# The adaLN columns beyond shift1 and scale1 are multiplied inside the input projection

### What is the reference?

```
mod = silu(c) @ w_mod + b_mod               # w_mod is 2048 x 12288, c has 9 rows
sh1, sc1, g1, sh2, sc2, g2 = split(mod, 6)  # 2048 columns each
u = x * (1 + sc1) + sh1
z = u @ w_in                                # 2048 x 14336, the input projection
...                                         # two convolution branches, their outputs, gates
x = LN1(ALPHA * x + (1 + g1) * m)           # the first use of g1
u2 = x * (1 + sc2) + sh2                    # the first use of sh2, sc2
x = LN2(ALPHA * x + (1 + g2) * PEER(u2))    # g2; PEER gathers 2 x 16 rows for 8 heads and each token
```

### Which lines change?

The modulation stage stops after group 7 (`FIRST`). The 16 groups left (`REST`, numbered r) are multiplied in the input projection, four in each g, one in each of its groups q = 0 to 3: after units 0, 2, 4 and 6, TensorE runs 16 matmuls (`rest_units`: 4 blocks of 128 columns x 4 row blocks) into columns 288 to 415 of the same banks, which the projection leaves free. In the next group, after its unit 5, four small matmuls (`rest_fold`) fold them into columns 416 on. The copy between (`rest_copy`) is ScalarE's for q = 0 and 2 and VectorE's for q = 1 and 3; `rest_add` is VectorE's. The units of `w_mod` are now loaded by GpSimd into `restRing` (4 slots of 512 KB), which lies where `xT` lay: GpSimd first stores the scaled `xT` in memory, waits, and reads it back after the last rest group; `product(2)` waits for that. The register loops of the projection on TensorE, ScalarE and VectorE become written-out code.

```diff
@@ SyncE
-            with sp.Fori(2, NMOD) as c:
+            with sp.Fori(2, FIRST) as c:
                 mod_units(c)
@@ GpSimd
+            pool.wait_ge(x_scaled, 1)
+            pool.dma_start(xScratch, xT[:, :, :].rearrange("p a b -> p (a b)")).then_inc(x_saved, 16)
+            pool.wait_ge(x_saved, 16)
+            def rest_unit(v):
+                col = (FIRST + v // UNITS) * 512
+                k = 2 * (v % UNITS)
+                at_least(pool, rest_pair, (v - MRING) // 2 + 1)
+                pool.dma_start(restRing[:, v % MRING], w_mod_v[:, k:k + 2, col:col + 512])\
+                    .then_inc(rest_in[v % MRING], 16)
+            for g in range(NG):
+                for v in range(MQ * UNITS * g, MQ * UNITS * (g + 1)):
+                    rest_unit(v)
+                pool.wait_ge(tail_ready, g + 1)
...
+            pool.wait_ge(rest_pair, REST * UNITS // 2)
+            pool.wait_ge(mod_folded, NMOD)
+            pool.dma_start(xT[:, :, :].rearrange("p a b -> p (a b)"), xScratch).then_inc(x_back, 16)
@@ TensorE
+            def rest_units(r, p, set_):
+                m = FIRST + r
+                if p == 0:
+                    pe.wait_ge(mod_copied, m if r % MQ == 0 else m - 1)
+                for v in (UNITS * r + 2 * p, UNITS * r + 2 * p + 1):
+                    pe.wait_ge(rest_in[v % MRING], 16 * (v // MRING + 1))
+                for n in range(GC):
+                    for kc in range(4 * p, 4 * p + 4):
+                        at_ = NM * (kc % 4)
+                        slot = (UNITS * r + kc // 2) % MRING
+                        mm = nc.tensor.matmul(ps[at_:at_ + NM, set_ + n, MCOL:MCOL + P], siluC[:, kc, :],
+                                              restRing[:, slot, kc % 2, n * P:(n + 1) * P], ...)
+                mm.then_inc(rest_pair, 1)
...
-            in_group(0, 0)
-            in_group(1, 1)
-            with pe.Fori(1, NIN // 2) as i:
-                in_group(2 * i, 0)
-                in_group(2 * i + 1, 1)
+                    weight_unit(c, c % 2, u)
+                    if q < MQ and u % 2 == 0:
+                        rest_units(MQ * g + q, u // 2, bank_set(c))
+                    if 1 <= q <= MQ and u == 5:
+                        rest_fold(MQ * g + q - 1, bank_set(c))
@@ ScalarE, ahead of the projection
             for k in range(4):
-                mod_copy(FIRST + k, k % 2)
                 act.wait_ge(src_ready, k + 1)
                 split_part(k, ybT)
@@ VectorE, ahead of the projection
             for k in range(4):
                 modulate(k, xT, SH1, SC1)
-                pre_mod(2 * NG + k, k % 2)
                 split_low_part(0, k, ybT)
@@ VectorE, ahead of product 2
+            dve.wait_ge(x_back, 16)
```

More of the change, by code:

```diff
@@ L39 @@
 NMOD = 6 * NG
+FIRST = 2 * NG
+REST = NMOD - FIRST
+MQ = 4
+MRING = 4
+MCOL, FCOL = 288, 416
 NM = 32
@@ L152, in hybrid_step @@
         modZ = at("modZ", M0 + 13824, [P, 2, 512])
+        restRing = at("restRing", 0, [P, MRING, 2, 512])
+        restZ = [at("restZ0", 173568, [P, GC, P]), at("restZ1", 16384, [P, GC, P])]
         xRaw = at("xRaw", 159744, [P, 2, D])
@@ L227, in hybrid_step @@
         raw_in = [sem(f"raw_in{k}") for k in range(RING)]
+        x_saved = sem("x_saved")
+        x_back = sem("x_back")
+        rest_in = [sem(f"rest_in{k}") for k in range(MRING)]
+        rest_pair = sem("rest_pair")
         hi_ready = sem("hi_ready")
@@ L506, in _ @@
             pe.wait_ge(turned_out, 12)
[L507 to L516, removed]
+            for c in range(2, FIRST):
+                mod_group(c, c % 2)
+                if c > 2:
+                    mod_fold(c - 1, (c - 1) % 2)
+            mod_fold(FIRST - 1, 1)
+            pe.wait_ge(mod_out, FIRST)
             def weight_unit(c, par_, u):
@@ L533, in weight_unit @@
                 mm.then_inc(mm_unit, 1)
-            def in_group(c, par_):
+            def rest_units(r, p, set_):
[9 more added lines that the diff above has]
+                        mm = nc.tensor.matmul(ps[at_:at_ + NM, set_ + n, MCOL:MCOL + P], siluC[:, kc, :],
+                                              restRing[:, slot, kc % 2, n * P:(n + 1) * P],
+                                              start=False, stop=(kc >= NCH - 4), skip_group_check=True)
+                mm.then_inc(rest_pair, 1)
@@ new lines, in rest_fold, with in_group @@
+            def rest_fold(r, set_):
+                m = FIRST + r
+                pe.wait_ge(mod_copied, m + 1)
+                pe.wait_ge(mod_out, m if r % MQ == 0 else m - 1)
+                for n in range(GC):
+                    mm = nc.tensor.matmul(ps[:, set_ + n, FCOL:FCOL + NMC], restZ[r % 2][:, n, :], sel[:, :],
+                                          start=False, stop=True, skip_group_check=True)
+                mm.then_inc(mod_folded, 1)
+            def in_group(g, q):
+                c = NQ * g + q
@@ L543, in _ @@
-            in_group(0, 0)
-            in_group(1, 1)
-            with pe.Fori(1, NIN // 2) as i:
-                in_group(2 * i, 0)
-                in_group(2 * i + 1, 1)
+                    weight_unit(c, c % 2, u)
[3 more added lines that the diff above has]
+                        rest_fold(MQ * g + q - 1, bank_set(c))
+            for g in range(NG):
+                for q in range(NQ):
+                    in_group(g, q)
@@ L744, in mod_copy @@
                 nc.scalar.activation(modZ[:, par_, :], ps[:, 4 * par_, :], ACT.Copy).then_inc(mod_copied, 1)
[L747 to L752, removed]
+            for c in range(FIRST):
+                mod_copy(c, c % 2)
             for k in range(4):
-                mod_copy(FIRST + k, k % 2)
                 act.wait_ge(src_ready, k + 1)
@@ L757, in _, with rest_copy @@
             nc.scalar.activation(xT[:, :, :], xT[:, :, :], ACT.Copy, scale=ALPHA).then_inc(x_scaled, 1)
[L758 to L762, removed]
+            act.wait_ge(mod_unit, UNITS * FIRST)
+            def rest_copy(g, q):
+                r = MQ * g + q
+                m = FIRST + r
+                act.wait_ge(mod_copied, m)
+                act.wait_ge(mod_folded, m - 1)
+                nc.scalar.activation(restZ[r % 2][:, :, :], group(NQ * g + q, MCOL, MCOL + P), ACT.Copy)\
+                    .then_inc(mod_copied, 1)
             def evacuate(g, q):
@@ L810, in in_groups @@
                                 cbS[:, :, :, HB:HB + DEC_T], ACT.Copy).then_inc(tail_ready, 1)
-            in_groups(0, True)
-            with act.Fori(1, NG) as g:
-                in_groups(g, False)
+            for g in range(NG):
+                in_groups(g, g == 0)
             keep_conv(NG - 1)
@@ L1070, in _ @@
                      ps[:, bset(g), 8 * HA:8 * (HA + HB)])])
-            with dve.Fori(1, NG) as i:
-                pre_mod(2 * i, 0)
-                pre_mod(2 * i + 1, 1)
+            for c in range(2, FIRST):
+                pre_mod(c, c % 2)
             def tokens4(t):
@@ L1108, in _, with rest_copy, rest_add @@
                 modulate(k, xT, SH1, SC1)
-                pre_mod(2 * NG + k, k % 2)
                 split_low_part(0, k, ybT)
-            with dve.Fori(NG + 2, NMOD // 2) as i:
-                pre_mod(2 * i, 0)
-                pre_mod(2 * i + 1, 1)
+            def rest_copy(g, q):
+                r = MQ * g + q
+                m = FIRST + r
+                dve.wait_ge(mod_copied, m)
+                dve.wait_ge(mod_folded, m - 1)
+                V.tensor_copy(restZ[r % 2][:, :, :], group(NQ * g + q, MCOL, MCOL + P)).then_inc(mod_copied, 1)
+            def rest_add(g, q):
+                c = NQ * g + q
+                m = FIRST + MQ * g + q - 1
+                dve.wait_ge(mod_folded, m + 1)
+                dve.wait_ge(mm_unit, UNITS * (c + 1))
+                dve.wait_ge(psum_free, c + 1)
+                at_ = modT[:, m * GC:(m + 1) * GC, :]
+                V.tensor_tensor(at_, at_, group(c, FCOL, FCOL + NMC), ALU.add).then_inc(mod_out, 1)
             def weights(c, u):
@@ L1235, in _ @@
             dve.wait_ge(x_scaled, 1)
[L1236 to L1239, removed]
+            for g in range(NG):
+                in_groups(g, first=(g == 0), last=(g == NG - 1))
             def weights_ahead(w):
```

18 lines of the change are left out of this document (13 added, 5 removed).

### Where does the old version spend its time?

How to read it: one execution, slowest core, us unless ns; L and a number is a source line. 1 busy time by engine, 2 the same in 40 slices (tenths; PEclk the granted TensorE clock), 3 DMA queues, 4 the chain that set the end, 5 groups by cost and what they waited for, 6 DMA issues and landing times.

```text
span 3027.8 us, 35482 instructions
## 1 busy us (share of the span) xinstructions
PE 2516.6 (83%) x12244; PEld 1670.5 (55%) x12244; DVE 1711.7 (57%) x3143; ACT 656.4 (22%) x916; POOL 560.4 (19%) x604
## 2 busy tenths in 40 slices
PE   4888999999999999997957777777777777777777
PEld 2211799999999899997932222222323222222223
DVE  1010388787979845545485555555565665555541
ACT  0010333333333344336330110001111101111001
POOL 0000000000000000000033333333333343333331
PEclk9899999999999999998979999999999999999999
DMA  6999655555554544453589999999999899999996
GB/s 208 337 387 387 230 159 172 165 162 167 161 172 147 188 157 156 153 174 108 202 321 421 421 417 411 419 411 417 412 386 407 361 422 416 419 417 417 416 422 225
DMA packets 233730, 904.64 MB, mean 299 GB/s; under 512 B 18567, under 2 KB 18567, under 8 KB 158663
## 3 DMA queue, kind: packets, MB, share of 16 engines
q0 software_dynamic: 83840, 607.95, 48.9%
q1 hardware_dynamic: 149805, 295.65, 29.1%
HBM read 899.73 MB, written 5.51 MB: 299 GB/s over the span
## 4 chain that ended last, share of the span: by engine, by line
PE 45%; DMA 35%; DVE 12%; issue 5%; ACT 1%; POOL 0%; SPq 0%; DVEq 0%; POOLq 0%; ACTq 0%
DMA vRing<-in_peer_v,idxV 21%; PE ps L527 12%; PE ps L531 12%; PE ps L529 12%; PE ps L696 7%; DMA modRing<-in_w_mod 7%; DMA uRow<-in_peer_u,idxU 6%; DVE uRow L1494 4%; DVE acc L1159 1%; PE ps L480 1%; PE ps L454 1%; DMA xsRaw<-in_x_sample 1%; DVE wL L1118 1%; DVE onehot L1441 0%; DVE onehot L1444 0%
## 5 line engine op out<-in xcount | busy, mean ns | idle before, releaser
L696 PE MATMUL ps<-vRing,diag 128*128 128x512 f32 x2304 | 1080.3, 615 | 369.4 <-DMA vRing<-in_peer_v,idxV 342.8
L696 PEld LDWEIGHTS ps<-vRing,diag 128*128 128x128 f32 x2304 | 428.3, 195 | 1019.5 <-issue 903.2
L1494 DVE SCALAR_TENSOR_TENSOR uRow<-uRow,ps 128x2048 f32<-128x2048 f32 x288 | 654.9, 2286 | 531.6 <-DMA uRow<-in_peer_u,idxU 517.2
L527 PE MATMUL ps<-actH,wH 128*128 128x288 f32 x2816 | 841.1, 299 | 19.9 <-DVE actL L1097 12.1
L529 PE MATMUL ps<-actL,wH 128*128 128x288 f32 x2816 | 836.2, 297 | 0.0
L531 PE MATMUL ps<-actH,wL 128*128 128x288 f32 x2816 | 833.2, 296 | 0.0
L1118 DVE TENSOR_TENSOR wL<-raw,wH 128x1024 fp32r<-128x1024 f32 x352 | 428.3, 1222 | 321.3 <-ACT wH L738 317.2
L527 PEld LDWEIGHTS ps<-actH,wH 128*128 128x128 f32 x2816 | 532.3, 189 | 24.8 <-issue 19.5
L531 PEld LDWEIGHTS ps<-actH,wL 128*128 128x128 f32 x2816 | 535.2, 190 | 0.0
L529 PEld LDWEIGHTS ps<-actL,wH 128*128 128x128 f32 x2816 | 533.1, 189 | 0.1
L738 ACT ACTIVATE wH<-raw 128x1024 fp32r<-128x1024 f32 x352 | 373.2, 1061 | 656.8 <-PE ps L531 608.6
(11 more groups left out here) (193 smaller groups left out, 807.2 us busy)
## 6 DMA issues: line engine op xcount, KB each, us to landing
raw<-in_w_in SPq DMA_DIRECT2D x224, 512.0 KB, 3.6
modRing<-in_w_mod SPq DMA_DIRECT2D x192, 512.0 KB, 9.5
raw<-in_w_b_out SPq DMA_DIRECT2D x32, 512.0 KB, 3.6
raw<-in_w_a_out SPq DMA_DIRECT2D x32, 512.0 KB, 3.6
raw<-in_w_o SPq DMA_DIRECT2D x32, 512.0 KB, 3.6
raw<-in_w_q SPq DMA_DIRECT2D x32, 512.0 KB, 3.6
uRow<-in_peer_u,idxU POOLq DMA_INDIRECT x288, 16.5
vRing<-in_peer_v,idxV POOLq DMA_INDIRECT x288, 15.3
```

The lines of the kernel that those rows point to most:

```text
L527: nc.tensor.matmul(out, wh, actH[:, kc, :], start=(kc == 0), stop=False, skip_group_check=True)
L696: mm = nc.tensor.matmul(ps[:, 4 + n, :], diag[:, k, :], vRing[:, k % 4, n * 512:(n + 1) * 512], start=(first and k == 0), stop=True, skip_ ...
L1494: V.scalar_tensor_tensor(out=row, in0=row, scalar=1.0, in1=ps[:, 0:4, :].rearrange("p b n -> p (b n)"), op0=ALU.mult, op1=ALU.mult, accum_ ...
```

### How long did it take before?

| | |
|---|---|
| median of 3 runs | 3028.55 us |
| span of the profiled execution | 3027.8 us |
| modulation stage and loads ahead of it, to the first matmul of the projection | 324.4 us |
| input projection, to the first matmul of the next product | 732.5 us |
| the four products and PEER | 1970.9 us |

### What did the forecast say?

DMA bytes were taken to bound the first stage, TensorE the projection. From the profiled 3027.8 us, -152 + 12 + 77 + 16 + 0 = -47 us gave 2980.8, stated as 2981 us; range 2956 to 3016 us, chance 0.73.

### Faster or slower?

The kernel now needs 1.5% less time.

The changed kernel takes 2980.52 us, the median of 4 runs (2979.36 to 2982.00), beside 3029.36 us of the kernel before, now of 4 runs too (3027.43 to 3032.62): a ratio of 0.985 (95% interval 0.983 to 0.986). The forecast was 2981 us. The profiled span went from 3027.8 to 2980.2 us, 47.6 us less; the first matmul of the next product moved from 1056.88 to 1009.17 us, 47.7 us less. So all of the gain lies ahead of that matmul, and what follows it takes 1971 us in both.

What follows compares the result with a forecast made beforehand.

Steps and rivals of the forecast that it cites:

- start of the projection: Input projection's first work on TensorE: at 172.4 us in place of 324.4 us, -152.0 us.
- wait at the start: After TensorE's first projection unit: waits 9.3 us for two `restRing` loads, plus 2.7 us slow restart; +12.0 us (5 to 18).
- 64 breaks: Rest matmuls between projection units, nothing hiding them: 1.20 us each, +77 us in all, between 65 and 92.
- 16 folds: Folds of the rest groups, now bare in the projection: 0.98 us each, +16 us, between 14 and 20.
- last stretch: Projection from 940 to 1056.9 us, TensorE idle 5.5 us behind VectorE's taps: 0 us, between -5 and +10.
- What bounds the kernel: First stage as fast as its bytes, 10.84 us a group; projection without spare TensorE time, 610.00 of 610.00 us busy.
- The front: Chain from group 7 to the projection: `shift1` and `scale1` ready at 149.5 us, `xT` scaled at 170.0, start at 172.4.
- The sample scores: Run of 32 recorded matmuls in 1.31 us; its difference to product 0's sum gave 1.43 us a break, not taken.
- The loads: `w_mod` loads on GpSimd's queue in the projection: 14.0 us available, about 1.1 + 5.4 us needed, costed at nothing.
- The front end: Rival in the breaks: TensorE's front end binds, 2.48 us a break, 159 us in all, 3063 us; chance 0.08.
- the work as spare time: Rival in the projection: breaks and folds hidden, costing 0, 2888 us; everything below 2956 us got 0.03.
- Late loads: Rival in the projection: `w_mod` loads take 16.5 us to land, too late for breaks; +101 us, 3082 us; chance 0.10.

### Why was the prediction right?

By its terms, read from the trace after:

| term | predicted | measured |
|---|---|---|
| start of the projection | -152.0 | 171.92 - 324.39 = -152.5 |
| wait at the start | +12.0 | +12.2 (group 0: 45.10 us, less 25.60, breaks 4.8, and 2.5 of slow start that before had too) |
| 64 breaks | 64 x 1.20 = +77 | 64 x 1.21 = +77 |
| 16 folds | 16 x 0.98 = +16 | 16 x 0.89 = +14.3 |
| last stretch | 0 (-5 to +10) | +1.1 (gaps 13.3 to 14.4: +2.8 inside the groups, -1.7 in the closing sum) |

*What bounds the kernel.* Held: a group costs DMA time in the first stage and TensorE time in the projection. The run without the 16 groups shows both sides at once, 150.8 and 103.1 us.

*The front.* The chain of `modulate`, splits and scaling came out within half a microsecond: `u` started at 149.25 us (149.5 predicted), the scaling ended at 169.5 (170.0). (The prediction's own addends give 172.3 us for the first matmul, not 172.4.)

*The start wait.* Held in its place; that its size came out is luck in part. The store took 8.7 us (10.1 predicted) and the two loads 8.6 us from the first issue (6.5), and these two misses put their landing at 187.4 us (187.2). TensorE waited 10.5 us (9.3), and the slow restart took 1.7 (2.7). The run with the ring beside `xT` took away just this term.

*The breaks.* Edges of 0.35 us and two cycles a column, drawn from product 0's sums over channels, held within 0.03 us: with half of the columns a break is 0.77 us (0.78), with twice the rounds 2.08 us (2.05). The sample scores pointed to 1.43 us, too high by 0.22.

*The loads.* Held: TensorE waits once. The margin is smaller than "14.0 us against 6.5" sounds: with the two slots taken away nearly the whole gain is lost.

*The last stretch.* That the zero was nearly met is luck: three parts cancelled, two that the text had named without a price and one that it hadn't seen. In us of gaps inside the last three groups: 7.0 before, 4.3 with breaks and without the read among them, 11.8 with the read and without breaks, 9.8 with both. So the breaks take off 2 to 2.7 us, and the read adds 4.8 to 5.5, together +2.8. The closing sum, whose clock didn't fall in the changed kernel, took 1.7 us off again; in one execution of each kernel nothing shows that the change did this. The 5.5 us of idle TensorE time from which the text starts fall short of the 13.3 us of gaps, since the closing sum and the slow steps count as busy time, and 2.3 us of the 5.5 are the closing sum's wait for ScalarE, not VectorE's taps. In the changed kernel VectorE isn't full there, it waits for the late load:

```profile
943.00:979.00 36.00, 28.96 (x198) 28.04 (x197) 29.69 (x80) 9.29 (x12) 1.71 (x3) 0.91 0.67 237
```

With the loads on time it is full (56.76 of 57.00 us, above).

*The rivals.* The front end fell to the run with half of the columns, the work as spare time to the one without it (103.1 us, not 0). Late loads didn't occur, but two slots fewer bring them about.

### What carries over to other kernels?

Work that a later stage needs can leave a stage bound by its bytes for one that has bytes to spare, but its price in the second stage is that stage's own bound: here 10.8 us of DMA time against 5.7 us of TensorE time a group, and the stretch in which both stood still took two groups for nothing. The price of short matmuls between long ones is a fixed edge per break and then columns, so here few long breaks beat many short ones, as long as the ring holds their rows. A buffer that must first be emptied to memory puts a wait at the start and a large read at the end, each among the loads of a full pipeline; both were worth moving. Two numbers that agree can still hide two misses: the start wait and the last stretch were met as sums, not by their parts.

### What did the runs show of the hardware?

- Sixteen matmuls with 32 columns of weights (32 recorded) put between full ones cost 0.35 us and two cycles at 2.4 GHz per column and round of four, at 64 columns, at 128 and at twice the rounds (0.77, 1.21, 2.08 us).
- Halving the ring left the median landing of a 512 KB load at 5.4 us, and still cost 43 us: two loads issued one behind the other took 6.7 us at the median, and the next break came 6.3 us after the first issue.
- With a DMA read of 2304 KB and a copy of 1664 KB among loads of 512 KB, ScalarE's longest wait for one of these loads was 17.1 us, with the copy alone 12.2 us, with neither 4.5 us; in the window with both the engines moved only 237 GB/s.
- The same 32 recorded matmuls behind the same 2.33 us without work took 2.15 us at a granted clock of 1.00 and 3.82 us at 0.55.
